# Depthwise-conv taps over four engines, with the first loads, the keys and the cross attention in another order

### What is the reference?

```python
def causal_dwconv(full, w):                     # w: (31, D) in the Conformer module
    return lax.conv_general_dilated(full, w[:, None, :], (1,), 'VALID', ..., feature_group_count=D)

def conformer_conv(h, buf, w1, b1, dw, dwb, ln_g, ln_b, w2, b2):   # layer 1
    a, gt = jnp.split(h @ w1 + b1, 2, axis=-1)
    u = a * jax.nn.sigmoid(gt)
    full = jnp.concatenate([buf, u], axis=1)
    c = layernorm(causal_dwconv(full, dw) + dwb, ln_g, ln_b)
    return jax.nn.silu(c) @ w2 + b2, full[:, -30:]

def cross_attn(h, mk, mv, wq, wo):              # layers 0 and 1
    q = (h @ wq).reshape(b, t, 4, 256)
    p = softmax(einsum('bthd,bmhd->bhtm', q, mk) * 256 ** -0.5)
    return einsum('bhtm,bmhd->bthd', p, mv).reshape(b, t, D) @ wo
# layer 0 begins with h @ w_in (retention and stick-breaking attention over 1024 keys
# and, for the sample row, over 8 gathered pages), then @ w_out
```

### What was edited?

- Conv: TensorE does 3 taps of a chunk where it did 6. GpSimd does 6: one multiply over a view in which six windows of `uc`, shifted by one element each, overlap, then three adds; VectorE does 20 where it did 23, and adds the sum of GpSimd. `mem1` unit 12 is split earlier on GpSimd.
- Start: the first four memory units are loaded ahead of `par` and x, and the first `rk` unit ahead of the second part of x. ScalarE makes the high parts of x ahead of their squares, and copies the memory products out one after each square. TensorE goes through `rk` term by term over all six banks. The squares of the window `xw` and their 16 matmuls are gone: the window's row scales are picked from those of x.
- Pages and caches: the store of `sbk` is issued ahead of the 16 page gathers; the 2 MB of the layer-0 memory cache are loaded after wout tile 5 and wq0 tile 2, where they were loaded right after the stick-breaking output. One page product is done later on VectorE, and one weighed sum later on TensorE.
- Cross attention: probabilities, maxima, copies of transposed probabilities, the sample's transposes and a table load in another order.
- End: the gain of the final norm is multiplied in on ScalarE, and VectorE scales in two wide instructions.

```diff
-PE_TAPS = 6
+PE_TAPS = 3
+POOL_TAPS = 6
...
-                elif n == 2:
+                elif n == MEM_FIRST:
                     load(prm[:, :], a["par"], "ld_prm")
                     x_load(0)
-                elif n == 4:
-                    x_load(1)
-                elif n == 5:
-                    x_load(2)
-                elif n == 6:
-                    x_load(3)
-                    load(con[:, :], a["con"], "ld_con")
-                elif n == 7:
+                elif n in (MEM_FIRST + 1, MEM_FIRST + 2, MEM_FIRST + 3):
+                    x_load(n - MEM_FIRST)
+                    if n == MEM_FIRST + 3:
+                        load(con[:, :], a["con"], "ld_con")
+                elif n == MEM_FIRST + 4:
...
-            def cache_loads(l):
-
-                load(cmk[:, :, :], a["cmk"][l], "ld_cm")
-                load(cmv[:, :, :], a["cmv"][l], "ld_cm")
...
+            pool.wait_ge(ss("sk_ev"), H)
+            store(o["sbk"][:, :, 0:2], kT[:, :, 0:2])
+            store(o["sbk"][:, :, 2:2 + P], kT[:, :, XC - P:XC])
             pool.wait_ge(ss("pt_rows"), 1)
...
-            stores_done()
             pool.wait_ge(ss("av_ev"), H)
-            cache_loads(0)
...
+            done(pool, "wout", 5)
+            load(cmk[:, :, :], a["cmk"][0], "ld_cmk")
+            done(pool, "wq0", 2)
+            load(cmv[:, :, :], a["cmv"][0], "ld_cmv")
...
+            def tap_sums(c):
+
+                pool.wait_ge(ss("c_u"), c + 1)
+                if c:
+                    pool.wait_ge(ss("c_pl"), c)
+                if c >= 2:
+                    pool.wait_ge(ss("c_o"), c - 1)
+                at = PE_TAPS + 2
+                u = uc[:, c, 4 + at:4 + at + W1 - 2]
+                windows = bass.AP(u.tensor, u.offset, [u.ap[0], [1, POOL_TAPS], [1, W1 - 2]])
+                step(pool.tensor_tensor(
+                    ptap[:, :, :], windows,
+                    taps[:, c, 3 + at:3 + at + POOL_TAPS].unsqueeze(2).broadcast_to((P, POOL_TAPS, W1 - 2)), ALU.mult))
+                step(pool.tensor_tensor(ptap[:, 0:3, :], ptap[:, 0:3, :], ptap[:, 3:6, :], ALU.add))
+                step(pool.tensor_tensor(ptap[:, 0, :], ptap[:, 0, :], ptap[:, 1, :], ALU.add))
+                pool.tensor_tensor(pacc[:, c % 2, :], ptap[:, 0, :], ptap[:, 2, :], ALU.add).then_inc(ss("c_pl"), 1)
...
             for c in range(DIAG_RING):
                 diagonals(c)
             done(pool, "dn0", KC - 1)
             load(us[:, :, :], a["stc"], "ld_us")
+            tap_sums(0)
             for c in range(DIAG_RING, KC):
                 lo("mem1", c + 1)
+                tap_sums(c - 3)
                 diagonals(c)
             for c in range(9, 12):
                 lo("mem1", c)
+                tap_sums(c - 4)
             pool.wait_ge(ss("c_pe"), KC)
-            cache_loads(1)
+            lo("mem1", 12)
+            load(cmk[:, :, :], a["cmk"][1], "ld_cmk")
             pool.wait_ge(ss("c_us"), 1)
             pool.dma_start(o["cvs"], us[:, :, :]).then_inc(ss("stored_c"), 16)
             pool.wait_ge(ss("c_o"), KC + 1)
             pool.dma_start(o["cvp"], uc[:, :, W0 - (W_CONV - 1):W0]).then_inc(ss("stored_c"), 16)
-            for c in range(12, 16):
+            for c in range(13, 15):
                 lo("mem1", c)
+            done(pool, "w2", 3)
+            load(cmv[:, :, :], a["cmv"][1], "ld_cmv")
+            lo("mem1", 15)
...
+            def keys_by_term(kk, w_h, w_l):
+
+                for n, (x, w) in enumerate(((xh, w_h), (xh, w_l), (xl, w_h))):
+                    if n == 0:
+                        pe.wait_ge(ss("w_hi"), SPLIT_NO["rk", kk] + 1)
+                        pe.wait_ge(ss("x_hi"), 2 * kk + 2)
+                    elif n == 1:
+                        pe.wait_ge(ss("w_lo"), SPLIT_NO["rk", kk] + 1)
+                    else:
+                        pe.wait_ge(ss("x_lo"), 2 * kk + 2)
+                    for c in WIDE["rk"][0]:
+                        if kk == 0 and n == 0 and c in (4, 5):
+                            pe.wait_ge(ss("mk_ev"), MEM_FIRST)
+                        for k in (2 * kk, 2 * kk + 1):
+                            ins = mm(ps[:, c, :], x[:, k, tok(c):tok(c) + P], w[:, (k % 2) * 512:(k % 2 + 1) * 512],
+                                     start=k == 0 and n == 0, stop=k == KC - 1 and n == 2)
+                        if kk == 3 and n == 2 and c != WIDE["rk"][0][-1]:
+                            ins.then_inc(ss("wide_done"), 1)
+                ins.then_inc(ss("split_used"), 1)
...
-                if kk == 1:
+                if kk == 2:
                     pe.wait_ge(ss("ld_con"), 16)
                     pe.wait_ge(ss("x_acc"), KC)
                     pe.wait_ge(ss("mk_ev"), MEM_FIRST)
                     for g in range(2):
                         ins = mm(ps[:, 6 + g, 0:XG], ones, acc_x[:, g * XG:(g + 1) * XG], start=True, stop=True)
                     ins.then_inc(ss("x_sum"), 1)
-                elif kk == 2:
+                elif kk == 3:
                     pe.wait_ge(ss("x_rt"), 1)
-                    pe.wait_ge(ss("xw_sq"), 1)
-                    mm(ps[:, 6, 0:XG], ones, acc_x[:, 2 * XG:3 * XG], start=True, stop=True)
-                    for k in range(KC):
-                        ins = mm(ps[:, 7, 0:LAST2], ones, sqw[:, k, :], start=k == 0, stop=k == KC - 1)
-                    ins.then_inc(ss("x_sum"), 1)
+                    mm(ps[:, 7, 0:XG], ones, acc_x[:, 2 * XG:3 * XG], start=True, stop=True).then_inc(ss("x_sum"), 1)
 
...
-                pe.wait_ge(ss("xs_p"), l + 1)
-                for m in range(MT):
-                    ins = pe.transpose(ps[:, 2, MEM + m * H:MEM + (m + 1) * H], cpr[0:H, m * P:(m + 1) * P],
-                                       con[0:H, C_ID:C_ID + H])
-                ins.then_inc(ss("xs_t"), 1)
...
+                    if i == 2:
+                        pe.wait_ge(ss("xs_p"), l + 1)
+                        for m in range(MT):
+                            ins = pe.transpose(ps[:, 2, MEM + m * H:MEM + (m + 1) * H], cpr[0:H, m * P:(m + 1) * P],
+                                               con[0:H, C_ID:C_ID + H])
+                        ins.then_inc(ss("xs_t"), 1)
...
-                square_x(c)
-                high_x(c)
-                if c % 2 == 0:
-                    hi("rk", c // 2)
-                elif c // 2 < 2:
-                    memory_out(0, c - 1)
-                    memory_out(0, c)
-            act.wait_ge(ss("ld_xw"), 16)
-            fn(sqw[:, :, :], xw[:, :, :], ACT.Square, ss("xw_sq"), scale=D ** -0.5)
+            for i in range(4):
+                high_x(2 * i)
+                high_x(2 * i + 1)
+                hi("rk", i)
+                for c in (2 * i, 2 * i + 1):
+                    square_x(c)
+                    if c < MEM_FIRST:
+                        memory_out(0, c)
+            hi("mem0", MEM_FIRST)
...
-            page_products(4, 6)
             exponents(1)
             scores(2)
+            page_products(4, 6)
...
+                    if m == 0:
+                        probabilities(0)
...
+                turned_out(0)
...
+                turned_out(1)
...
-                for n in range(PE_TAPS + 2, W_CONV):
+                first = PE_TAPS + 2 + POOL_TAPS
+                for n in range(first, W_CONV):
...
-                ready(tt(total, partial(c, (W_CONV - 2 - PE_TAPS) % 2), total, ALU.add))
+                ready(tt(total, partial(c, (W_CONV - 2 - first) % 2), total, ALU.add))
+                dve.wait_ge(ss("c_pl"), c + 1)
+                ready(tt(total, pacc[:, c % 2, :], total, ALU.add))
...
-            norm(6, X1, W1, PCOL["g_final"])
+            row_scale(6, W1)
+            dve.wait_ge(ss("n_h"), KC * 6)
+            for i in range(2):
+                part = Hn[:, 4 * i:4 * i + 4, 0:W1]
+                tt(part, part, rst_n[:, 0:W1].unsqueeze(1).broadcast_to((P, 4, W1)), ALU.mult, ss("y_ok"))
```

More of the change, by code:

```diff
@@ L336, in build @@
         within(where["G."])
+        pacc = place("pacc", [P, 2, W1 - 2], at=where["qx"])
+        ptap = place("ptap", [P, POOL_TAPS, W1 - 2], at=where["pacc."])
+        assert where["ptap."] <= where["V"]
         ps = ctx.enter_context(nc.psum_tensor("ps", [P, 8, 512], F32))
@@ L467, in _ @@
             for c in (0, KC // 2):
-                sp.wait_ge(ss("n_h"), KC * 5 + c + KC // 2)
+                sp.wait_ge(ss("y_ok"), c // 4 + 1)
                 sp.dma_start(o["y"][:, c:c + KC // 2, :], Hn[:, c:c + KC // 2, 0:W1]).then_inc(ss("stored_y"), 16)
@@ L527, in _ @@
                         bounds_check=NPAGES * P - 1, oob_is_err=False).then_inc(ss(f"ld_pg{n}"), 16)
-            pool.wait_ge(ss("sk_ev"), H)
-            store(o["sbk"][:, :, 0:2], kT[:, :, 0:2])
-            store(o["sbk"][:, :, 2:2 + P], kT[:, :, XC - P:XC])
             pool.wait_ge(ss("wide_ev"), len(TARGETS))
@@ L572, in diagonals, with step @@
                     ALU.mult).then_inc(ss("c_dg"), 1)
+            steps = [0]
+            def step(ins):
```

(88 more changed lines are left out.)

### Where does the old version spend its time?

The page is one execution under the profiler, slowest core; times in us unless marked ns, Lnnn a source line. Parts: engine busy times, 40 slices in busy tenths (PEclk is TensorE's granted clock), DMA queues, the critical chain, the costliest instruction groups (busy, mean ns, idle before and its releaser), DMA issues.

```text
span 890.1 us, 13588 instructions; the slowest of 8 cores (880.8 to 890.1 us)
## 1 busy us (share of the span) xinstructions
PE 844.1 (95%) x5654; PEld 789.5 (89%) x5654; DVE 383.9 (43%) x850; ACT 269.8 (30%) x516; POOL 165.8 (19%) x106
## 2 busy tenths in 40 slices
PE   4799999999999998998999999999999989999994
PEld 4679888889996887997999999999987969999994
DVE  1949980000136753137134444017994262455401
ACT  3745412121032532223233332012325322333300
POOL 3435903132021231021001102003433100000000
PEclk9999999999999998999999999999999999999998
DMA  8932432016073429991478898874568877899962
GB/s 254 306 106 89 149 94 71 25 49 173 1 219 109 146 83 211 310 267 66 136 214 249 243 262 247 238 222 156 176 190 206 256 219 245 270 291 291 297 191 25
DMA packets 44013, 163.54 MB, mean 184 GB/s; under 512 B 5136, under 2 KB 6192, under 8 KB 42160
## 3 DMA queue, kind: packets, MB, share of 16 engines
q1 hardware_dynamic: 39936, 144.31, 54.6%
q0 software_dynamic: 4016, 18.37, 7.5%
HBM read 156.43 MB, written 6.22 MB: 183 GB/s over the span
## 4 chain that ended last, share of the span: by engine, by line
PE 84%; DMA 6%; DVE 5%; issue 2%; POOL 1%; ACT 1%; SPq 0%; DVEq 0%; POOLq 0%; ACTq 0%
PE ps L708 37%; PE ps L672 14%; PE ps L1063 10%; PE ps L753 5%; PE ps L644 4%; DMA pgk<-in_ck,pt 4%; PE ps L624 3%; DMA raw<-in_wts 2%; PE ps L936 1%; PE ps L1030 1%; PE ps L926 1%; PE ps L799 1%; PE ps L1083 1%; PE ps L983 1%; DVE ps L1503 1%
## 5 line engine op out<-in xcount | busy, mean ns | idle before, releaser
L708 PE MATMUL ps<-Hn,raw_wl 128*128 128x164 f32 (+1 forms) x832 | 112.9, 294 | 0.0
L708 PE MATMUL ps<-Hn,raw 128*128 128x164 f32 (+1 forms) x832 | 111.1, 294 | 0.0
L708 PEld LDWEIGHTS ps<-Hn,raw_wl 128*128 128x128 f32 x832 | 110.0, 190 | 1.1 <-issue 0.4
L708 PEld LDWEIGHTS ps<-Hn,raw 128*128 128x128 f32 x832 | 109.1, 190 | 0.4 <-issue 0.2
L480 POOL TENSOR_TENSOR wl<-raw,wh 128x1024 fp32r<-128x1024 f32 x32 | 80.3, 2522 | 123.0 <-ACT wh L1122 123.0
L1122 ACT ACTIVATE frow<-U,prm 128x164 f32<-128x164 f32 (+1 forms) x88 | 44.9, 510 | 102.1 <-DVE U L1500 101.9
L672 PE MATMUL ps<-wh,xh 128*128 128x512 f32 x176 | 70.7, 401 | 4.9 <-DVE xl L1503 4.9
L1500 DVE TENSOR_TENSOR X<-ps,X 128x164 f32<-128x164 f32 (+1 forms) x40 | 12.6, 315 | 140.2 <-PE ps L1063 77.1
L672 PE MATMUL ps<-wh,xl 128*128 128x512 f32 x176 | 70.3, 399 | 0.0
L672 PE MATMUL ps<-wl,xh 128*128 128x512 f32 x176 | 69.8, 397 | 0.0
L1500 DVE TENSOR_TENSOR U<-ps,rst_n 128x164 f32<-128x164 f32 (+1 forms) x88 | 27.5, 312 | 92.4 <-PE ps L708 92.2
(11 more groups left out here) (274 smaller groups left out, 1398.6 us busy)
## 6 DMA issues: line engine op xcount, KB each, us to landing
raw<-in_wts SPq DMA_DIRECT2D x140, 512.0 KB, 5.3
raw_wl<-in_wts SPq DMA_DIRECT2D x96, 512.0 KB, 5.4
raw_wh<-in_wts SPq DMA_DIRECT2D x24, 512.0 KB, 5.7
xk<-in_xk SPq DMA_DIRECT2D x4, 1026.0 KB, 18.4
out_mk<-mkT POOLq DMA_DIRECT2D x2, 1024.0 KB, 8.6
out_mv<-mv POOLq DMA_DIRECT2D x2, 1024.0 KB, 11.2
cmk<-in_cmk POOLq DMA_DIRECT2D x2, 1024.0 KB, 8.5
cmv<-in_cmv POOLq DMA_DIRECT2D x2, 1024.0 KB, 12.9
```

What stands on the lines that cost most here:

```text
L708: ins = mm(ps[:, bank(t), 0:n], w[:, k * P:(k + 1) * P], rhs(k), start=k == 0, stop=k == KC - 1)
```

### How long did it take before?

| | before |
|---|---|
| time, median of 3 runs | 891.05 us (889.76 to 912.25) |
| the profiled execution's own time | 891.91 us |
| its span, slowest core (all: 880.8 to 890.1) | 890.1 us |
| TensorE busy | 844.1 us, 95% |
| VectorE busy | 383.9 us, 43% |
| ScalarE busy | 269.8 us, 30% |
| GpSimd busy | 165.8 us, 19% |
| granted TensorE clock, mean | 0.980 |

### What did the forecast say?

The prediction took TensorE to set the time (844.1 of 890.1 us busy). Its terms, 3.5 + 4 + 4.5 + 5 + 1 = 18 us, took 891 to 873 us, 8 times in 10 between 862 and 885.

### Faster or slower?

The kernel now needs 0.52% more time.

| | before | changed |
|---|---|---|
| median of 8 runs each, beside each other | 901.65 us (888.52 to 995.85) | 894.68 us (893.19 to 1016.74) |
| ratio to the kernel before | 1 | 1.0052, 95% interval 1.0037 to 1.0066 |
| span of the profiled execution, slowest core | 890.1 us | 892.9 us |
| TensorE busy | 844.1 us | 842.0 us |
| VectorE / GpSimd busy | 383.9 / 165.8 us | 378.0 / 187.4 us |

The two medians can't be set against each other, as several executions of the kernel before were disturbed ones; the ratio leaves those out. By it the change costs 4.6 us (0.0052 of 889).

The account below looks back on a forecast made before the run.

Parts of the forecast that it names:

- Start: Start of the kernel: 16 matmuls over the squared window go, earlier loads' gain given back at two banks; 3.5 us saved.
- Pages: Page stage: gathers run serially behind a store, TensorE waits for whatever it gains before the page product; sum 0.
- second step: Page stage: earlier exponents and sample rows, given no term of their own; the stage's sum was 0.
- Wout: Behind the page product: the 4.2 us wait for first wout units nearly vanishes, 2 MB of caches moved; 4 us saved.
- Conv: Conv stage: three TensorE taps fewer for 8 chunks save 5 us; after some friction, 4.5 us saved.
- the rival that I held strongest: Conv: GpSimd's cost doubles or it and VectorE block each other; conv loses 15 us, about 893 us; no separate chance.
- Cross attentions: Both cross attentions: TensorE idles 3.2 and 4.6 us; reordering may take 2.5 us from each, 5 us saved.
- End: End of the kernel: the changed final norm gives 1 us.

### Why was the prediction wrong?

The prediction was 873 us with a range from 862 to 885, "faster by over 2%" at even odds; the kernel became 0.5% slower. The outcome's main cause is that four reorderings outside the conv (the key store ahead of the page gathers, the last sum of squares behind the last rk step, one page product later, one weighed sum later) lengthened chains on other engines until TensorE had to wait for them, and that it came out of these waits at the lower clock. With the key store put back behind the gathers and the last sum of squares made 5.6 us earlier, the kernel took 882.1 us instead of 894.7; with the page product and the weighed sum also in their old order it took 877.3 us, 1.3% less than the kernel before.

- **Start: forecast 3.5 us saved, measured 3.9 us lost.** The forecast said that the 16 matmuls over the squared window go, and that two PSUM banks which ScalarE frees late take back the gain of earlier loads. Both held in kind: the rk products ended at 67.3 instead of 72.7 us, 5.4 us earlier, though TensorE waited 4.2 us for those banks. What it missed is the chain that begins with the last sum of squares: root, row scales, scaled window, rk copies on ScalarE, and only then the memory copy that frees TensorE's next bank. That chain took 12 us (67.9 to 79.8). In the kernel before the whole last rk step, 8.3 us, ran over it; the change put the sum behind that step. TensorE idled 6.2 us on all 8 cores. On the slowest its granted clock was then 0.55 of full speed from 80 to 86 us, nearly all of it at the lower of its two levels, 1.2 instead of 2.4 GHz. With the sum moved ahead by two thirds of a step the wait was 1.1 us, the clock stayed at 1.00, the next stage began at 80.4 instead of 88.2 us and the kernel took 888.5 us instead of 894.7.
- **Pages: forecast no change, measured 8.3 us lost.** The forecast had the right chain (16 gathers one after another, now behind a store) and said that TensorE only gives back what it gained. It priced the store at nothing beyond that. In fact the first gather took 16.8 us where it took 9.8, the last key gather was issued 46.8 to 50.7 us after the stage's first load on GpSimd's queue instead of 42.5 to 44.5, and on four cores TensorE waited 2.3 to 4.3 us for a weight loaded beside it. Which share is the traffic of the store and which the later start of the gathers stays open. With the store back alone the stage went from 98.6 to 91.7 us and the kernel to 888.5 us. The small half of the store, 512 pieces of 8 bytes, gave about 2 us of this, if anything (892.3 us with it alone moved back, and an interval that overlaps that of the changed kernel).
- **The same stage, second step: the removed waits.** The forecast let the earlier exponents and the earlier sample rows count for nothing. They cost 4 to 5 us: with the store and the sum mended the kernel took 877.3 us in the old order and 882.1 in the new. What each of the two cost was not measured. The short waits at the weighed sums turned into one wait of 2.2 to 6.8 us for the sums behind the eighth gather, after which, on the slowest core, 16 matmuls filled 7.4 us at a clock of 0.58, and the sample rows waited 1.6 us for ScalarE to free their bank.
- **Wout: forecast 4 us, measured 3.3 us, and not all of it is sure.** The forecast took away the 4.2 us that TensorE waited for the first weights of this product, as 2 MB of cache loads no longer stood ahead of them. That wait was gone, but it had stood on the slowest core alone: the others had waited 0 to 2.7 us there. The stage from the products of page values to cross attention 0 took 40.0 us before, 36.7 changed, and 38.2 in the kernel before with the new conv alone, which leaves this stage as it was. So the traces bear out 1.5 to 3.3 us. That the moved cache loads gave them is argued: no run moved these alone.
- **Conv: forecast 4.5 us, measured 4.8 us in the stage**, and 3.2 us of the whole in the kernel before with this part alone (885.9 us). TensorE's taps were forecast as 5 us less and took 5.4 us less: 6.7 us where they took 12.1, with two records in the trace for each tap (48 and 96). VectorE kept up only just, as forecast: behind the conv TensorE waited 1.9 us for it on every core, 0.7 before. GpSimd's multiply of 780 elements over six overlapping windows took 1.49 us, beside 1.47 us for 768 plain ones: as forecast. VectorE's taps were not slowed (351 ns each on the slowest core, 348 before; the median core has 348 in both), though GpSimd was busy for 40.9 of 67 us instead of 22.4. The Trainium skill, page "SBUF — State Buffer", section "SBUF: two separate sides", says that GpSimd and VectorE exclude each other only where VectorE's instruction runs in a two-port mode or has two SBUF inputs. The taps have one input in PSUM, and the trace agrees; it also shows the other side, as the next section tells. So the rival that I held strongest, that the two engines slow each other and the conv grows by 15 us, did not happen. That the 893 us I gave it lie near the 894.7 us measured is chance: the loss was in other stages.
- **Cross attentions: forecast 5 us, measured 3.3 us** (2.4 and 0.9), and the second gave 1.7 us back right behind it, where the wo1 tiles took 16.2 us instead of 14.5 (medians of the cores). The spell at the lower clock had only moved: on the slowest core the granted clock was 0.93 within the second attention and 1.00 behind it before, 1.00 and then 0.89 in the changed kernel. The forecast took 2.5 us off the second one's idle time, which stayed at 4.6 us: its chain runs over VectorE, and the reordering took no work off it.
- **End: forecast 1 us.** From TensorE's last down product to the end it took 9.8 us on the median core instead of 11.0, so about 1.2 us were saved. That is not clear of the spread: the kernel with the new conv alone, whose end is the old one, took 10.2 us, and single cores lie between 9.1 and 13.1 us.

The steps that failed are the start and the page stage: the forecast put the moved sum, what the store does to the gathers, and the two reorderings at nothing, and priced none of the chains behind them. Their sum was forecast as 3.5 us saved and came to 12.2 us lost; the sum of the other stages was 14.5 us forecast and about 10.7 us by the medians of the cores, with 0.5 us lost between cross attention 0 and the down projection behind it (the slowest cores, by which the ratio goes, lost some 3 us more than the medians).

### What carries over to other kernels?

When a step of a busy engine is moved behind other work, list the chain that begins with it on the other engines and ask what still runs over that chain: here 12 us of it had been covered by 8.3 us of matmuls. A store with time to spare does not belong ahead of a serial chain of loads: here it cost 6 us. Behind such a chain an earlier arrival of TensorE bought nothing here; it made one wait of 2.2 to 6.8 us out of short ones. Read a wait on all cores before it becomes a term of the sum: the 4.2 us in front of wout stood on one core of eight. In a change of many parts, price the parts that look like mere order as carefully as the one in the title: here only parts of that kind lost time.

### What did the hardware show that I had not expected?

- **One wait is dearer than its length.** Waits of 6.2 and 6.8 us were each followed by 6 to 7.4 us at a granted clock of 0.55 to 0.58; with the first of them cut to 1.1 us the clock stayed at 1.00. Long waits are not the only cause: in the kernel before, the clock also fell behind a wait of 2.5 us (0.77 from 287.3 to 294 us), and in the changed kernel the clock was 0.62 from 349.7 to 367.9 us, where TensorE was busy throughout, first with 64 products of one column each. The Trainium skill, page "TensorE: Matmul & The Clock Gate", section "What's actually happening", has the throttled clock as the default, which activity releases. The trace agrees: at the start of the changed kernel a group of 8 matmuls of 256 columns took 1.91 us, and from 17.8 us on 1.12 us, though the profile gives a granted clock of 1.00 from the start on.
- **VectorE with two SBUF inputs is held by GpSimd.** In the changed kernel the low parts of x, all the same instruction, took 1.3 us when GpSimd was idle and 3.4 us when it ran a subtraction (`wl`, start us, us):

```profile
33.49 1.28 DVE L1547 SCALAR_TENSOR_TENSOR xl<-xk,prm,xh 128x1026 fp32r<-128x1026 f32 x1
...
34.76 3.39 POOL L482 TENSOR_TENSOR wl<-raw,wh 128x1024 fp32r<-128x1024 f32 x1 [2.28 <-ACT wh L1169]
35.82 3.41 DVE L1547 SCALAR_TENSOR_TENSOR xl<-xk,prm,xh 128x1026 fp32r<-128x1026 f32 x1
```

- **A store slows the gather behind it by more than its size suggests.** With 260 KB of key store ahead, the first gather took 15.1 to 17.6 us on five cores and 11.3 to 11.8 us on three (9.0 to 13.0 us before, on all, issue to issue), and from the issue of the first key gather to that of the eighth it took 43.4 to 47.3 us instead of 40.6 to 42.6. With the store behind the gathers again these were 8.6 to 13.3 and 40.5 to 42.3 us. The whole load of one 512 KB weight unit took 5.7 us in the median.
